# The recurrent branch four projection tiles sooner, the final norm ahead of the attention

### Which function is being tuned?

```python
def reference(...):
    x = first_block(...)            # ends with rmsnorm(x, g_final)
    return second_block(x, mem_2, ...)

def second_block(x, mem, ...):
    ...
    h = rms_norm(x, ln1_w[l])
    proj = h @ w_in[l]              # 512 x 1024 times 1024 x 2560
    xr, xg, q, k, v = ...           # five parts of 512 columns
    y_rnn = recurrent_group(xr, xg, ...)
    y_att = chunk_band_attention(q, k, v, rel_bias[l])
    mixed = jnp.concatenate([rms_norm(y_rnn, ...), rms_norm(y_att, ...)], axis=-1)
    x = x + mixed @ w_out[l]
    ...

def recurrent_group(xr, xg, conv_w, conv_b, w_a, b_a, w_x, b_x, lam):
    xc = conv(xr, conv_w) + conv_b               # causal, depthwise, 4 taps
    r = sigmoid(xb @ w_a + b_a)                  # 8 blocks of 64
    i = sigmoid(xb @ w_x + b_x)
    log_a = -8.0 * r * softplus(-lam)
    a = exp(log_a)
    u = sqrt(-expm1(2.0 * log_a)) * (i * xc)
    h = associative_scan(h -> a * h + u)
    return gelu(xg) * h
```

### Which lines change?

The gates of the recurrence are multiplied beside tiles 4 to 7 rather than 8 to 11, and ScalarE's functions of the branch come four tiles sooner with them, as does the root of the final norm's mean (`FIN_AT`). VectorE's list is put in another order: roots and scans come sooner between the weight rests, and the final norm of `x`, one reciprocal and eight updates, which was spread over the first ten steps of the attention, stands ahead of the last two weight rests.

```diff
-FIN_AT = 17
+FIN_AT = 13
...
-                if 8 <= h < 12:
-                    c = h - 8
+                if 4 <= h < 8:
+                    c = h - 4
                     pe.wait_ge(s["conv2_ready"], c + 1)
...
-                if h == 12:
+                if h == 8:
                     act.wait_ge(s["gates_ready"], 2 * CT)
...
-                for c in {12: (0,), 13: (1, 2, 3)}.get(h, ()):
+                for c in {8: (0,), 9: (1, 2, 3)}.get(h, ()):
...
-                for c in {14: (0, 1), 15: (2, 3)}.get(h, ()):
+                for c in {10: (0, 1), 11: (2, 3)}.get(h, ()):
...
-                for c in {17: (0, 1), 18: (2, 3)}.get(h, ()):
+                for c in {13: (0, 1), 14: (2, 3)}.get(h, ()):
                     act.wait_ge(s["rec_u"], c + 1)
...
-            proj_rest2(4)
-            proj_rest2(5)
...
-            for c in range(CT):
-                if c % 2:
-                    proj_rest2(6 + c // 2)
-                rec_gated(c)
+            rec_gated(0)
+            proj_rest2(4)
+            rec_gated(1)
+            rec_gated(2)
+            proj_rest2(5)
+            rec_gated(3)
             rec_root(0)
+            proj_rest2(6)
+            for c in range(1, CT):
+                rec_root(c)
+            proj_rest2(7)
             proj_rest2(8)
-            rec_root(1)
-            rec_root(2)
-            proj_rest2(9)
-            rec_root(3)
             for c in range(CT):
                 rec_scan(c)
-                if c % 2:
-                    proj_rest2(10 + c // 2)
+            proj_rest2(9)
+            norm_recip(2 * L + 1)
+            for k in range(KD):
+                stt(xT[:, k, :], xT[:, k, :], pc2[:, E_FIN + k:E_FIN + k + 1], rs[:, :], ALU.mult, ALU.mult).then_inc(s["x_updated"], 1)
+            proj_rest2(10)
+            proj_rest2(11)
...
-            def final_x(j):
-
-                if j == 1:
-                    norm_recip(2 * L + 1)
-                if 2 <= j < KD + 2:
-                    stt(xT[:, j - 2, :], xT[:, j - 2, :], pc2[:, E_FIN + j - 2:E_FIN + j - 1], rs[:, :], ALU.mult, ALU.mult).then_inc(s["x_updated"], 1)
-
-            attention(JOBS2, L * UNITS, L * PTILES, lambda job, m: bias_of(job[2] + m), ready_bias, final_x)
+            attention(JOBS2, L * UNITS, L * PTILES, lambda job, m: bias_of(job[2] + m), ready_bias)
```

### What does the profiler show before the change?

How to read it: one execution, slowest core, us unless ns; L and a number is a source line. 1 busy time by engine, 2 the same in 40 slices (tenths; PEclk the granted TensorE clock), 3 DMA queues, 4 the chain that set the end, 5 groups by cost and what they waited for, 6 DMA issues and landing times.

```text
span 2551.1 us, 33127 instructions
## 1 busy us (share of the span) xinstructions
PE 2320.6 (91%) x11912; PEld 1609.3 (63%) x11912; DVE 1171.0 (46%) x2263; ACT 869.3 (34%) x1607; POOL 80.7 (3%) x84
## 2 busy tenths in 40 slices
PE   5999989999998999889999999969989689887886
PEld 3777567888886775568888867846966333333332
DVE  4435755534535346645525434575542432323234
ACT  3323643322324224723313334553442121212122
POOL 0000000000000000000000000000000111111110
PEclk7998799999999996999999999989999799999998
DMA  8563035323332751033233222202413699999996
GB/s 267 174 184 106 2 112 153 98 77 109 92 89 74 207 166 34 2 100 83 99 91 99 95 81 76 89 18 66 149 50 139 232 395 405 405 411 400 413 387 269
DMA packets 251789, 414.43 MB, mean 162 GB/s; under 512 B 21447, under 2 KB 226897, under 8 KB 239185
## 3 DMA queue, kind: packets, MB, share of 16 engines
q1 hardware_dynamic: 235649, 398.25, 44.6%
q0 software_dynamic: 11520, 8.43, 1.0%
q10 hardware_dynamic: 4432, 5.24, 0.6%
HBM read 420.24 MB, written 25.17 MB: 175 GB/s over the span
## 4 chain that ended last, share of the span: by engine, by line
PE 75%; DMA 8%; DVE 8%; issue 4%; ACT 3%; SPq 1%; ACTq 0%; DVEq 0%; PEldq 0%; POOLq 0%; PEld 0%
PE bank L724 9%; PE bank L725 9%; PE bank L726 9%; DMA arena<-in_expert_up_w 7%; PE bank L652 6%; PE bank L654 6%; PE bank L653 6%; PE bank L1104 5%; PE bank L1105 3%; PE bank L771 2%; PE bank L1113 2%; PE bank L745 2%; PE bank L761 2%; PE bank L632 2%; PE bank L603 1%
## 5 line engine op out<-in xcount | busy, mean ns | idle before, releaser
L652 PE MATMUL bank<-hT_r,arena_r 128*128 128x512 f32 x704 | 295.9, 420 | 32.8 <-DVE arena_r L1667 20.7
L1104 PE MATMUL bank<-arena,xT 128*64 128x512 f32 x560 | 262.6, 625 | 49.7 <-DMA arena<-in_expert_up_w 35.8
L654 PE MATMUL bank<-hT_r,arena_r 128*128 128x512 f32 x704 | 277.6, 394 | 0.0
L726 PE MATMUL bank<-hT_r,arena_r 128*128 128x512 f32 x704 | 275.3, 391 | 0.0
L1105 PE MATMUL bank<-arena,xT 128*64 128x512 f32 x560 | 262.9, 626 | 0.0
L653 PE MATMUL bank<-arena_r 128*128 128x512 f32 x656 | 258.7, 394 | 0.0
L725 PE MATMUL bank<-arena_r,S_r 128*128 128x512 f32 x528 | 207.0, 392 | 0.0
L2226 DVE TENSOR_TENSOR hT<-hT,bank 64x512 f32<-64x512 f32 x80 | 54.8, 685 | 318.6 <-PE bank L1092 292.5
L1104 PEld LDWEIGHTS bank<-arena,xT 128*64 128x64 f32 x560 | 78.6, 144 | 165.6 <-issue 147.5
L652 PEld LDWEIGHTS bank<-hT_r,arena_r 128*128 128x128 f32 x704 | 134.1, 191 | 74.6 <-ACT hT_r L1239 21.5
L654 PEld LDWEIGHTS bank<-hT_r,arena_r 128*128 128x128 f32 x704 | 133.8, 190 | 29.1
(11 more groups left out here) (432 smaller groups left out, 4418.8 us busy)
## 6 DMA issues: line engine op xcount, KB each, us to landing
arena<-in_expert_gate_w SPq DMA_DIRECT2D x32, 2048.0 KB
arena<-in_expert_up_w SPq DMA_DIRECT2D x32, 2048.0 KB, 20.5
arena<-in_expert_down_w SPq DMA_DIRECT2D x32, 2048.0 KB, 13.8
arena<-in_w_up SPq DMA_DIRECT2D x88, 512.0 KB, 5.0
arena<-in_w_in SPq DMA_DIRECT2D x68, 512.0 KB, 6.3
arena<-in_w_down SPq DMA_DIRECT2D x40, 512.0 KB, 3.9
arena<-in_w_mod SPq DMA_DIRECT2D x16, 1024.0 KB, 10.3
S<-in_w_mod SPq DMA_DIRECT2D x32, 512.0 KB, 4.6
```

What stands on the lines that cost most here:

```text
L652: mm(b[:, :], w_h, hT_r[:, k, :], start=start, stop=False)
L654: return mm(b[:, :], w_l, hT_r[:, k, :], start=False, stop=stop)
L726: return mm(b[:, :], w_slot(arena_r, i, piece)[:, at:at + P], hi, start=False, stop=stop)
L1104: mm(bank[half][gate0:gate0 + SUB, :], x, expert_weights(slot, 0)[:, k, :], start=k == 0, stop=k == KD - 1)
```

### How long did it take before?

| | before |
|---|---|
| timed, median of 3 (us) | 2553.16 (2552.02 to 2556.88) |
| profiled execution, its own time (us) | 2552.92 |
| its span (us) | 2551.1 |
| PE busy in the span | 2320.6 us, 91% |
| VectorE (DVE) busy | 1171.0 us, 46% |
| ScalarE (ACT) busy | 869.3 us, 34% |
| mean granted TensorE clock | 0.95 |

### Did it help?

| | before | after |
|---|---|---|
| timed, median of 20 runs (us) | 2553.89 (2550.91 to 2561.15) | 2549.68 (2544.01 to 2552.94) |
| profiled execution, its own time (us) | 2552.92 | 2549.13 |
| its span (us) | 2551.1 | 2547.3 |
| mean granted TensorE clock | 0.950 | 0.949 |

A forecast was written before the change was run, and what follows sets the result against it. It took TensorE to bound the projection, then VectorE from the last tile until the attention is under way. An earlier attention start, 4.8 us, plus 5.5 us inside it, about 10.5 us, gave 2542.5 us, range 2536 to 2548.

The forecast's parts named there:

- The attention starts sooner by 4.8 us: At the attention's start: VectorE's last weight correction ends near 1657.6 instead of 1662.4, so the attention starts 4.8 us sooner.
- No new wait of TensorE in the projection: In the projection: four tiles of shift leave more than the moved norm's 9 us, so TensorE gets no new wait.
- 5.5 us from the norm's removal from the attention: In the attention: about 9 us of VectorE work removed gives about 4, 1 and half a microsecond, by successive job groups.
- Everything behind the attention unchanged: Behind the attention: not stated in the prediction; its sum has no term for any change there.
- Slower by weight rests that come late: In the projection: TensorE waits 8 us at each of two tiles, about 2559 us; slower by over 0.2%, chance 0.03.

### Why was the prediction right in direction and wrong in size?

The forecast was 2542.5 us, the kernel takes 2549.68: 4.2 us are saved, where about 10.5 were forecast. The main cause of the measured gain is the earlier recurrent branch: with that branch alone moved, and the norm left in the attention, the kernel took 2548.6 us, as little as the whole change in the same comparison (2548.0, against 2553.4 for the kernel before). The moved norm added nothing that these times show. The traces say why: what it gives in the attention is small or is lost again where TensorE falls to half clock. With unread matmuls put into TensorE's idle time (and one wait ahead of the attention that delayed nothing), the changed kernel took 2542.9 us. That is the forecast's figure by luck as much as by reason, as the filling also removes half clock that the kernel before has.

- **The attention starts sooner by 4.8 us: right.** The step said that VectorE's last weight rest would wait for ScalarE's copy alone. It does, with 6.76 us of waiting ahead of it, and the first reduction comes 4.65 us behind the start of that copy instead of 9.22: 4.6 us.
- **No new wait of TensorE in the projection: right.** TensorE is busy in 102.80 of 102.80 us up to the last tile, with the gates four tiles earlier and the norm ahead of the last two weight rests.
- **5.5 us from the norm's removal from the attention: mis-sized, a step that failed.** Cut by groups of four of the attention's 16 jobs, it said 4, 1 and half a microsecond. In the first trace of the change the first group gave 3.9 us, the second nothing (13.0 to 13.1 us), and the third lost 1.3 us (10.5 to 11.8), so that the stretch from the attention's first reduction to the reciprocal behind it gave 2.6 us (55.8 to 53.2). In a second trace the three gave 3.9, 1.0 and 0.2 us, and the stretch 5.2 us (50.6). The step took the clock of the trace before as given: half clock in the second group, the full one from the third on. But the clock is not fixed to the group. In the changed kernel's first trace the half clock came back in the third group, and transposes in the second group that take 0.85 us at the full clock took 1.51. With the idle time filled, the clock stayed at 1.0 and the stretch took 49.1 us. How much of that is the norm's removal no single run shows; put together from groups at the full clock, with and without the norm, it is an estimated 5.4 us, close to what was forecast.
- **Everything behind the attention unchanged: wrong, the step that failed in both traces.** This was not said, but the sum rests on it. Behind the attention, the first pair of tiles of the out-projection waits 3.2 us for its second half in both kernels. Before, TensorE stayed at 2.4 GHz through it in both traces (11.0 us); in the changed kernel it fell to 1.2 GHz for 6.8 us in both traces, and the pair took 13.4 and 13.5 us. With unread matmuls in that wait alone it took 11.0 us again. That is 2.4 us of the missing gain by the traces; by the times that run was only about 1.3 us faster, with overlapping intervals. Another 1.4 us go farther on, between the next norm and the router, where both traces of the change have 6.8 us of half clock and both of before 3.4 (192.4 against 191.0 us).
- **Slower by weight rests that come late: did not happen**, as the unbroken projection shows.

The forecast's two gains, 4.8 and 5.5 us, add up to 10.3 us, which it rounded to 10.5. By stage, the first trace of the change says 4.6 + 2.6 - 2.4 - 1.4 = 3.4 us, and its execution is 3.8 us shorter than that of before (2549.13 against 2552.92); the second says 4.6 + 5.2 - 2.5 - 1.4 = 5.9 us, and its execution is 6.9 us shorter (2546.00). The medians say 4.2.

The Trainium skill, page "TensorE: Matmul & The Clock Gate", section "What's actually happening", says that "the default state is throttled, and activity releases the throttle". The traces agree where the clock fell: to 0.5 in the sparse start of the attention and in a 3.2 us wait, and it stayed at 1.00 over both where they were filled. In the kernel before, the clock also stayed at 1.00 over that same wait.

What stays open is why the same 3.2 us wait costs the clock in the kernels with the earlier branch and not in the two traces of before. Five traces without filling show it so, but no run changed only the point in time at which the wait falls. The stretch between the next norm and the router points the same way: it was at half clock for 3.4 us in both traces of before, for 6.8 in both of the change, and for none (189.3 us) with the branch alone moved, though its instructions are the same in all of them.

### What carries over to other kernels?

Where VectorE leaves the path in a stretch in which TensorE's clock is below 1.0, first work out what TensorE needs at that clock: here 13.0 us for four jobs became 13.1 in one trace and 12.0 in another, with 2.7 us of VectorE's work gone. Carry the sum through the later stages in which TensorE waits too, since the clock there can turn out other than in the trace before. Where idle time of TensorE in front of a busy stretch can't be closed, unread matmuls can keep the clock (5.2 us for 40 of them here), but look at the clock behind the filled stretch as well: in the kernel before, 63 of them kept it over the attention's first eight jobs, it fell in the next eight, and nothing was gained (2555.2 against 2553.4 us).

### What did the hardware show that was not expected?

- Added work made the kernel faster: with 40 unread matmuls in TensorE's idle time the changed kernel took 2542.9 us, against 2548.0 without them on the same chip.
- In the out-projection's first pair of tiles the same wait of 3.2 us ahead of the same matmuls was followed by the full clock in the kernel before and by 6.8 us of half clock in the changed one, and each kernel repeated its own in a second trace.
- Two traces of the changed kernel differ by 2.6 us in the attention (53.2 and 50.6 us), with the same instructions, and the clock goes with it: its first three groups of four jobs were granted 0.65, 0.74 and 0.86 in one and 0.50, 0.77 and 1.00 in the other, about 15.5 and 13.2 us of half clock in all (worked out from these shares and the groups' lengths).
